# Two transformer blocks on one core: order of the router products, and expert selection over all groups at once

### What does this kernel compute?

```python
def hier_moe(x, rg_w, rg_b, re_w, re_b, w_gate, w_up, w_down):
    lg = jnp.einsum('td,dg->tg', t, rg_w) + rg_b
    g_hot = jax.nn.one_hot(jnp.argmax(lg, -1), N_GROUPS)
    p_top = jnp.sum(jax.nn.softmax(lg, -1) * g_hot, -1, keepdims=True)
    le = jnp.einsum('td,gde->tge', t, re_w) + re_b
    le = jnp.einsum('tge,tg->te', le, g_hot)
    top_v, top_i = lax.top_k(le, 2)
    w_sel = jax.nn.softmax(top_v, -1)
    gate_e = jnp.sum(jax.nn.one_hot(top_i, 8) * w_sel[..., None], 1)
    gate = g_hot[:, :, None] * (p_top * gate_e)[:, None, :]
    for g in range(N_GROUPS):
        h = jax.nn.silu(einsum('td,edf->tef', t, w_gate[g])) * einsum('td,edf->tef', t, w_up[g])
        y = y + jnp.einsum('tef,efd->td', h * gate[:, g, :, None], w_down[g])

def first_block(...):
    for l in range(2):
        x = layer_norm(DEEPNORM_ALPHA * x + hybrid_mixer(x, ...), ln1_g[l], ln1_b[l])
        x = layer_norm(DEEPNORM_ALPHA * x + hier_moe(x, ...), ln2_g[l], ln2_b[l])
```

### Which lines change?

In the ring of PSUM banks and on PE, the router products of tile 0 now come ahead of the turns of tile 1. On DVE the best and second-best expert are found in all four groups side by side while the group is picked, and the group's mask is applied afterwards. DVE also writes a zero block, the sum for tile 0 and the sum of both tiles next to each other (`ranked`, laid over `DG`), so that PE's rank product is two matrix products of 96 columns instead of five of 32.

```diff
--- before.py
+++ after.py
@@ -158,8 +158,8 @@
             keys += [("ada", u), ("o", u)]
     keys += [("oT", t, h) for t in range(TT) for h in range(2)]
     keys += [("mix", n, t) for n in range(2) for t in range(TT)]
-    keys += [("x2T", t, h) for t in range(TT) for h in range(2)]
-    keys += [("rout", t) for t in range(TT)]
+    for t in range(TT):
+        keys += [("x2T", t, h) for h in range(2)] + [("rout", t)]
     for n, k in enumerate(keys):
         r.plan(k, n % 8)
     r.plan(("rank",), 7)
@@ -253,7 +253,6 @@
         WA = [sb(f"WA{h}", [P, 4, 2, 4, EH]) for h in range(2)]
         WC = sb("WC", [P, 4, 2, D])
         M12 = sb("M12", [P, 2, TT, NEXP])
-        MS = sb("MS", [P, TT, NEXP])
         OV = sb("OV", [P, 4, NEXP])
         RS = sb("RS", [P, 2, TT, NEXP])
         RSEL = sb("RSEL", [P, 2, TT, NEXP])
@@ -264,6 +263,8 @@
         IDC = SELT[0:1].rearrange("p t n -> p (t n)").rearrange("p (j e) -> p j e", j=16)
         SELG = sb("SELG", [P, TT, PAIR], F32R)
         DG = sb("DG", [P, 2, 2, TT, P])
+        ranked = DG[:].rearrange("p a s t n -> p (a s t n)")[:, 0:5 * NEXP].rearrange("p (b e) -> p b e", e=NEXP)
+        MS, MS2 = ranked[:, 0:2], ranked[:, 2:5]
         ROW = sb("ROW", [P, 4, SEQ])
         SG = [sb(f"SG{s}", [P, EH]) for s in range(2)]
         H = [sb(f"H{s}", [P, 2, P]) for s in range(2)]
@@ -570,11 +571,8 @@
                 pe.wait_ge(hot_rdy, l + 1)
                 r.claim(pe, key, l)
                 before, ones = RC[:, MC_LT:MC_LT + P], RC[:, MC_ONE:MC_ONE + P]
-                nc.tensor.matmul(out[:, 0:NEXP], before, MS[:, 0, :], start=True, stop=True)
-                nc.tensor.matmul(out[:, NEXP:2 * NEXP], before, MS[:, 1, :], start=True, stop=False)
-                nc.tensor.matmul(out[:, NEXP:2 * NEXP], ones, MS[:, 0, :], start=False, stop=True)
-                for t in range(TT):
-                    last = nc.tensor.matmul(out[:, 2 * NEXP:3 * NEXP], ones, MS[:, t, :], start=(t == 0), stop=(t == 1))
+                nc.tensor.matmul(out[:, 0:3 * NEXP], before, ranked[:, 0:3].rearrange("p b e -> p (b e)"), start=True, stop=False)
+                last = nc.tensor.matmul(out[:, 0:3 * NEXP], ones, ranked[:, 2:5].rearrange("p b e -> p (b e)"), start=False, stop=True)
                 r.fill_done(last, key)
 
             def gather(l, j):
@@ -761,8 +759,8 @@
                     pe.wait_ge(x_ready, 2 * TT * l + TT + t + 1)
                     for h in range(2):
                         turn(l, ("x2T", t, h), [X[:, t, (4 * h + j) * P:(4 * h + j + 1) * P] for j in range(4)])
-                pe.wait_ge(consts_in, (l + 1) * 16 * 9)
-                for t in range(TT):
+                    if t == 0:
+                        pe.wait_ge(consts_in, (l + 1) * 16 * 9)
                     for h in range(2):
                         r.read(pe, ("x2T", t, h), l)
                     dense(l, ("rout", t), [XT[:, k, t * P:(t + 1) * P] for k in range(KT)],
@@ -1052,20 +1050,6 @@
                     O[:, t, c0:c0 + 256].rearrange("p (h d) -> p h d", h=4), src.rearrange("p (h d) -> p h d", h=4),
                     bc(ST[:, 24:28], 2, HD), ALU.mult), key)
 
-            def first_max(dst, src, n, at):
-
-                mx = ST[:, 28:30]
-                nc.vector.tensor_reduce(mx, src, AX, ALU.max)
-                v.drain()
-                nc.vector.tensor_tensor(dst, src, bc(mx, 2, n), ALU.is_equal)
-                v.drain()
-                nc.vector.tensor_tensor(dst, dst, bc(c["ramp"][:, 0:n], 1, TT), ALU.mult)
-                v.drain()
-                nc.vector.tensor_reduce(ST[:, 30:32], dst, AX, ALU.max)
-                v.drain()
-                nc.vector.tensor_tensor(dst, dst, bc(ST[:, 30:32], 2, n), ALU.is_equal)
-                v.drain()
-
             def gathered(l, j, half):
 
                 key = ("ga", j, half)
@@ -1260,6 +1244,7 @@
                         if n == 1:
                             layer_norm(l, 1, t)
 
+                nc.vector.memset(MS2[:, 0, :], 0.0)
                 v.wait_ge(consts_in, (l + 1) * 16 * 9)
                 for t in range(TT):
                     key = ("rout", t)
@@ -1268,30 +1253,58 @@
                 v.drain()
                 lg, le = RT[:, 0, :, 0:GROUPS], RT[:, 0, :, GROUPS:]
                 ghot = RT[:, 2, :, 0:GROUPS]
-                first_max(ghot, lg, GROUPS, 3)
-                nc.vector.tensor_tensor(RT[:, 1, :, 0:GROUPS], lg, bc(ST[:, 28:30], 2, GROUPS), ALU.subtract).then_inc(rexp_in, 1)
-
-                le4 = le.rearrange("p t (g e) -> p t g e", g=GROUPS)
-                sel4 = RT[:, 3, :, 0:NEXP].rearrange("p t (g e) -> p t g e", g=GROUPS)
-                nc.vector.tensor_tensor(sel4, le4, bc(ghot, 3, EXP_PER), ALU.mult)
-                v.drain()
-                les = RT[:, 4, :, 0:8]
-                nc.vector.tensor_reduce(les, RT[:, 3, :, 0:NEXP].rearrange("p t (g e) -> p t e g", g=GROUPS), AX, ALU.add)
-                v.drain()
-                hot1, hot2 = RT[:, 4, :, 8:16], RT[:, 4, :, 16:24]
-                first_max(hot1, les, 8, 3)
-                nc.vector.tensor_copy(ST[:, 16:18], ST[:, 28:30])
-                nc.vector.scalar_tensor_tensor(les, hot1, TAKEN, les, ALU.mult, ALU.add)
-                v.drain()
-                first_max(hot2, les, 8, 3)
-                nc.vector.tensor_tensor(ST[:, 18:20], ST[:, 28:30], ST[:, 16:18], ALU.subtract).then_inc(rexp_in, 1)
+                gmax, gone = ST[:, 28:30], ST[:, 30:32]
+
+                def by_group(ap):
+                    return ap.rearrange("p t (g e) -> p t g e", g=GROUPS)
+
+                def of_group(c0):
+                    return ST[:, c0:c0 + TT * GROUPS].rearrange("p (t g) -> p t g", t=TT)
+
+                le4, hot1, hot2, rest = by_group(le), by_group(RT[:, 3, :, 0:NEXP]), by_group(RT[:, 4, :, 0:NEXP]), by_group(RT[:, 5, :, 0:NEXP])
+                best1, best2, one_of = of_group(40), of_group(48), of_group(56)
+                ramp8 = bc(bc(c["ramp"][:, 0:EXP_PER], 1, GROUPS), 1, TT)
+                nc.vector.tensor_reduce(gmax, lg, AX, ALU.max)
+                nc.vector.tensor_reduce(best1, le4, AX, ALU.max)
+                v.drain()
+                nc.vector.tensor_tensor(ghot, lg, bc(gmax, 2, GROUPS), ALU.is_equal)
+                nc.vector.tensor_tensor(hot1, le4, bc(best1, 3, EXP_PER), ALU.is_equal)
+                v.drain()
+                nc.vector.tensor_tensor(ghot, ghot, bc(c["ramp"][:, 0:GROUPS], 1, TT), ALU.mult)
+                nc.vector.tensor_tensor(hot1, hot1, ramp8, ALU.mult)
+                v.drain()
+                nc.vector.tensor_reduce(gone, ghot, AX, ALU.max)
+                nc.vector.tensor_reduce(one_of, hot1, AX, ALU.max)
+                v.drain()
+                nc.vector.tensor_tensor(ghot, ghot, bc(gone, 2, GROUPS), ALU.is_equal)
+                nc.vector.tensor_tensor(hot1, hot1, bc(one_of, 3, EXP_PER), ALU.is_equal)
+                v.drain()
+                nc.vector.scalar_tensor_tensor(rest, hot1, TAKEN, le4, ALU.mult, ALU.add)
+                nc.vector.tensor_tensor(RT[:, 1, :, 0:GROUPS], lg, bc(gmax, 2, GROUPS), ALU.subtract).then_inc(rexp_in, 1)
+                v.drain()
+                nc.vector.tensor_reduce(best2, rest, AX, ALU.max)
                 v.wait_ge(arow_st, l * 64 + 64)
                 v.nop(nofuse=True)
-                for s, hot in enumerate((hot1, hot2)):
-                    nc.vector.tensor_tensor(M12[:, s].rearrange("p t (g e) -> p t g e", g=GROUPS),
-                                            bc(ghot, 3, EXP_PER), bc(hot, 2, GROUPS), ALU.mult)
-                v.drain()
-                nc.vector.tensor_tensor(MS[:], M12[:, 0], M12[:, 1], ALU.add).then_inc(hot_rdy, 1)
+                nc.vector.tensor_tensor(by_group(M12[:, 0, 0:1]), bc(ghot[:, 0:1], 3, EXP_PER), hot1[:, 0:1], ALU.mult)
+                nc.vector.tensor_tensor(by_group(M12[:, 0, 1:2]), bc(ghot[:, 1:2], 3, EXP_PER), hot1[:, 1:2], ALU.mult)
+                v.drain()
+                nc.vector.tensor_tensor(hot2, rest, bc(best2, 3, EXP_PER), ALU.is_equal)
+                nc.vector.tensor_tensor(best1, best2, best1, ALU.subtract)
+                v.drain()
+                nc.vector.tensor_tensor(hot2, hot2, ramp8, ALU.mult)
+                nc.vector.tensor_tensor(best1, best1, ghot, ALU.mult)
+                v.drain()
+                nc.vector.tensor_reduce(one_of, hot2, AX, ALU.max)
+                nc.vector.tensor_reduce(ST[:, 18:20], best1, AX, ALU.add).then_inc(rexp_in, 1)
+                v.drain()
+                nc.vector.tensor_tensor(hot2, hot2, bc(one_of, 3, EXP_PER), ALU.is_equal)
+                v.drain()
+                nc.vector.tensor_tensor(by_group(M12[:, 1]), bc(ghot, 3, EXP_PER), hot2, ALU.mult)
+                v.drain()
+                nc.vector.tensor_tensor(MS[:], M12[:, 0], M12[:, 1], ALU.add)
+                nc.vector.tensor_tensor(MS2[:, 1, :], M12[:, 0, 0, :], M12[:, 1, 0, :], ALU.add)
+                v.drain()
```

(1 more changed line is left out.)

### What does the profiler show before the change?

The page is one execution under the profiler, slowest core; times in us unless marked ns, Lnnn a source line. Parts: engine busy times, 40 slices in busy tenths (PEclk is TensorE's granted clock), DMA queues, the critical chain, the costliest instruction groups (busy, mean ns, idle before and its releaser), DMA issues.

```text
span 2408.1 us, 31776 instructions
## 1 busy us (share of the span) xinstructions
PE 2084.8 (87%) x11874; PEld 1442.0 (60%) x11874; DVE 1189.2 (49%) x2156; ACT 656.8 (27%) x1217; POOL 165.8 (7%) x155
## 2 busy tenths in 40 slices
PE   5998788888998747886998779999989997998997
PEld 2477432334586412323787668888867786865896
DVE  1045321112063401215738678666677786845766
ACT  1054210011252200112423121111125545632332
POOL 1000200001001100002442100000000000000000
PEclk9999799999998878998899889999989998999999
DMA  5459699984469578983322032222212234324553
GB/s 185 143 178 333 215 385 411 400 335 125 148 224 308 210 292 343 402 327 141 87 76 91 15 121 89 105 105 101 82 62 97 79 124 140 134 76 140 193 183 115
DMA packets 154032, 440.51 MB, mean 183 GB/s; under 512 B 12368, under 2 KB 14848, under 8 KB 145552
## 3 DMA queue, kind: packets, MB, share of 16 engines
q1 hardware_dynamic: 145216, 414.88, 46.6%
q0 software_dynamic: 8656, 23.50, 3.3%
HBM read 534.65 MB, written 1.21 MB: 223 GB/s over the span
## 4 chain that ended last, share of the span: by engine, by line
PE 38%; DVE 8%; ACT 3%; DVEq 3%; issue 1%; DMA 1%; ACTq 0%; SPq 0%; POOL 0%; POOLq 0%
PE bank L1995 22%; PE bank L2086 11%; PE bank L2137 4%; DVE ARENA L3067 1%; PE bank L2000 1%; ACT ARENA L2617 1%; DVE ARENA L2900 1%; DVE UT L2701 1%; DVEq L2703 0%; DVE XLO L2704 0%; DVEq L2691 0%; ACT ARENA L2394 0%; DVE UL L2704 0%; DVE XA L2692 0%; DMA W<-in_ffn_w 0%
## 5 line engine op out<-in xcount | busy, mean ns | idle before, releaser
L478 PE MATMUL bank<-WD,XT 128*128 128x512 f32 (+1 forms) x576 | 244.1, 586 | 6.9 <-ACT XT L797 5.0
L618 PE MATMUL bank<-WA,XG 128*32 128x512 f32 x1536 | 185.2, 626 | 74.7 <-DMA WA<-in_expert_w_up 62.9
L2427 ACT ACTIVATE WPH<-W 128x1024 fp32r<-128x1024 f32 x128 | 135.2, 1060 | 407.1 <-PE bank L1995 209.5
L478 PEld LDWEIGHTS bank<-WD,XT 128*128 128x128 f32 x576 | 111.0, 194 | 137.5 <-issue 130.0
L1995 PE MATMUL bank<-UH,WPH 128*128 128x512 f32 (+1 forms) x512 | 174.1, 340 | 6.8 <-DVE UL L2704 3.2
L1995 PE MATMUL bank<-UH,WPL 128*128 128x512 f32 (+1 forms) x512 | 172.8, 337 | 0.0
L1995 PE MATMUL bank<-UL,WPH 128*128 128x512 f32 (+1 forms) x512 | 172.7, 337 | 0.0
L618 PEld LDWEIGHTS bank<-WA,XG 128*32 128x32 f32 x1536 | 47.8, 114 | 201.2 <-issue 122.0
L2742 DVE TENSOR_TENSOR WPL<-W,WPH 128x1024 fp32r<-128x1024 f32 x128 | 153.6, 1220 | 17.6 <-ACT WPH L2427 17.5
L2086 PE MATMUL bank<-WPH,MHH 128*128 128x512 f32 x384 | 149.5, 389 | 0.0
L2086 PE MATMUL bank<-WPL,MHH 128*128 128x512 f32 x384 | 149.5, 389 | 0.0
(11 more groups left out here) (410 smaller groups left out, 3773.8 us busy)
## 6 DMA issues: line engine op xcount, KB each, us to landing
WA<-in_expert_w_gate SPq DMA_DIRECT2D x32, 2048.0 KB
WA<-in_expert_w_up SPq DMA_DIRECT2D x32, 2048.0 KB
WC<-in_expert_w_down SPq DMA_DIRECT2D x32, 2048.0 KB
W<-in_ffn_w SPq DMA_DIRECT2D x64, 1024.0 KB, 6.7
WD<-in_ada_w SPq DMA_DIRECT2D x48, 1024.0 KB, 7.1
WA<-in_expert_w_gate SPq DMA_DIRECT2D x64, 512.0 KB
WA<-in_expert_w_up SPq DMA_DIRECT2D x64, 512.0 KB
WC<-in_expert_w_down SPq DMA_DIRECT2D x32, 1024.0 KB
```

The lines of the kernel that those rows point to most:

```text
L478: last = nc.tensor.matmul(bank[r.bank(key)][:, 0:n], lhs[k], rhs[k], start=(k == 0), stop=(k == len(lhs) - 1))
L618: last = nc.tensor.matmul(bank[r.bank(key)][32 * g:32 * g + 32, :], xg[:, 4 * part + k, col:col + 32], WA[part][:, g, :, k, :], start=(par ...
L2427: nc.scalar.activation(piece_view(WPH, q), piece_src(i, q), ACT.Copy).then_inc(hi_done, 1)
```

### How fast was the old version?

| what | value |
|---|---|
| time, median of 3 runs | 2406.72 us (2405.45 to 2408.42) |
| profiled execution, own time | 2409.64 us |
| profiled execution, span | 2408.1 us |
| granted clock of TensorE, mean | 0.941 |
| PE busy | 2084.8 us, 87% |
| PEld busy | 1442.0 us, 60% |
| DVE busy | 1189.2 us, 49% |
| ACT busy | 656.8 us, 27% |
| DMA | 440.51 MB, mean 183 GB/s |

### What was expected?

The prediction took routing as one unhidden chain through PE and DVE, its savings reaching the end. Router 2.8, selection 0.7 and ranks 1.3 us make 4.8 per layer, 9.6 in two: 2397.1 us, range 2393.0 to 2401.5.

### Faster or slower?

Run time stayed within half a per cent, down by 0.24%.

| | before | after |
|---|---|---|
| time, median of 20 runs each | 2407.82 us (2402.37 to 2418.97) | 2403.10 us (2399.22 to 2411.54) |
| ratio, 95% interval | | 0.9976 (0.9966 to 0.9985) |
| profiled execution: own time; span | 2409.64 us; 2408.1 us | 2407.22 us; 2405.6 us |
| granted clock, mean | 0.941 | 0.941 |
| PE busy; PEld busy | 2084.8; 1442.0 us | 2083.8; 1437.7 us |

The changed kernel is faster: 0.9976 of 2407.82 us is 5.8 us less (3.6 to 8.2); the two medians differ by 4.7 us. The two spans differ by only 2.5 us, because each is one execution out of a spread of 12 us and more. Every instruction that was changed lies in it.

What follows compares the result with a forecast made beforehand.

Steps and rivals of the forecast that it cites:

- That the routing's saving reaches the end: Expert stage behind routing: its weight stream moves with the routing, so what the chain saves should reach the end.
- Router: Tile 0's 16 passes move into PE's 3.96 us idle time before tile 1's turns: 2.8 us saved per layer.
- Selection: DVE's choice of experts: 15 dependent steps of 0.36 us instead of 21, 5.4 us for 6.15, 0.7 saved per layer.
- Ranks: PE's rank products: two products, four passes, instead of five, ten passes; six passes of 215 ns, 1.3 us saved per layer.
- way to slower: Expert products: clock rises later, first quad's 64 passes at half clock, costing 16.4 us, 2413.5 us; slower by over 0.2%: 0.03.
- The rival, that only the clock moved: Experiments' theory B: time moved because TensorE's half-clock (1.2 GHz) stretches fell elsewhere, in the mixer too; no chance given.

### Why the forecast had the way right and the size too large

The main cause of the measured outcome: the chain of routing, on which PE and DVE wait for each other, got shorter by 3.39 us in layer 1 and 2.16 us in layer 2, 5.55 us together; the time fell by 5.8 us (3.6 to 8.2). The forecast had the mechanism and the way, with 4.8 us per layer, 9.6 in all, and 2397.1 us. The time of 2403.1 us lies outside its range of 2393.0 to 2401.5. A small part of that distance is not the change's: the kernel before took 2407.82 us in these runs, where 2406.72 had been measured. The steps that failed are the router's and the selection's terms, which were too large, and the gather, which the sum left out though it became 0.33 and 0.79 us longer.

**That the routing's saving reaches the end: right, as far as the noise lets one see.** The stretch meant here and below runs from PE's first turn of tile 0 to its first expert product. The expert stage's wait for weights behind it is unchanged (37.5 us in the second layer's experts, 37.4 before). A larger saving reached the end too: with PE's waits filled with unread products and GpSimd's second subtraction left out, the stretches of the changed kernel are 16.2 us shorter than those of the kernel before without these edits (67.37 to 51.14), and the time fell by 20.2 us (14.7 to 25.8). That 5.55 and 5.8 us agree so closely is in part luck, as the first is read from one execution of each kernel.

**Router, counted as 2.8 us per layer: mis-sized, measured 2.30 and 1.52 us.** The forecast started from 2.5 us and added something for a clock that PE's new work might keep up. The reverse was seen. In the changed kernel the clock was at half by tile 1's turns in both layers: its eight turns take 1.94 us, where layer 2 before had needed 1.17, and the copies and the 16 passes behind them start later by that; the passes themselves take 3.62 us, where 3.44 were counted. Before, the clock fell that early in layer 1 only (turns in 1.94 us), which is the layer that gained more. With unread products that held the clock through the turns and the router in both kernels, the router's share is 0.8 us per layer (the bias addition to tile 1's logits comes 9.60 and 8.82 us after the start of the stretch). The Trainium skill, page "TensorE: Matmul & The Clock Gate", section "What's actually happening", says that the throttled clock is the default and that activity releases it; by that rule, the filled kernels agree, as the clock in their stretches reads 0.82 to 1.00, against 0.59 to 0.64 in those without filling. The new order alone does not. It puts 16 passes into PE's wait of 3.96 us, and yet tile 1's turns took 1.94 us in all six layers of the three traces with the new order and at most one unread product ahead of them. In the three traces with the old order and no filling they took 1.06 to 1.94 us, and 1.94 in two of six layers. Why the clock falls earlier with the new order stays open.

**Selection, 0.7 us per layer: the steps were right, but a pause was left out; measured 0.34.** The forecast set 15 steps of 0.36 us, 5.4 us, against a measured total of 6.15 us. The diff has these 15 dependent steps, from the bias addition to the last of the sums that the merged rank products need. They took 5.77 us, because DVE stands idle for 0.43 us ahead of its first comparison, about 0.35 more than between its other steps; the profile shows nothing that it waits for. Without the 0.35 us the 15 steps take 5.42. After:

```profile
801.87 0.21 DVE L1268 TENSOR_REDUCE ST<-RT 128x8 f32<-128x64 f32 x1
802.50 0.23 DVE L1270 TENSOR_TENSOR RT<-RT,ST 128x8 f32<-128x8 f32 x1 [0.43 <-issue]
```

The kernel before has the same pause one step later, so the 6.15 us held it and the 15 times 0.36 did not:

```profile
806.01 0.17 DVE L1060 TENSOR_TENSOR RT<-RT,ST 128x8 f32<-128x8 f32 x1
806.61 0.17 DVE L1062 TENSOR_TENSOR RT<-RT,ramp 128x8 f32<-128x8 f32 x1 [0.42 <-issue]
```

The two extra sums for the rank products cost part of what the selection gains: with only the new selection DVE took 5.3 instead of 6.1 us, 0.8 less, and with only the merged rank products 6.45 us, 0.36 more.

**Ranks, 1.3 us: nearly right, measured 1.16.** With six passes fewer, 2.50 became 1.34 us.

**Gather: the missing term, minus 0.33 and 0.79 us.** From the first gather product to the first expert product, the changed kernel takes 7.26 and 7.18 us, before 6.93 and 6.39. The clock in it reads 0.65 and 0.66, before 0.69 and 0.76. Counted from the start of the stretch, the gather starts 3.7 and 3.0 us earlier, but its products go from 0.41 to 0.28 us each, which shows the clock's rise, only 3.0 and 1.2 us earlier. The gathers in the view by windows, before:

```profile
292.39:299.32 6.93, 5.98 (x33) 5.78 (x33) 1.52 (x3) 2.47 (x7) 0.00 (x0) 0.69 0.01 2
819.25:825.64 6.39, 5.43 (x33) 5.24 (x33) 1.52 (x3) 2.47 (x7) 0.00 (x0) 0.76 0.00 0
```

And after:

```profile
294.79:302.05 7.26, 6.31 (x32) 6.11 (x33) 1.52 (x3) 2.46 (x7) 0.00 (x0) 0.65 0.01 2
813.83:821.01 7.18, 6.22 (x33) 6.03 (x33) 1.52 (x3) 2.47 (x7) 0.00 (x0) 0.66 0.01 2
```

DVE and ACT do the same work in them, so the difference is PE's. With unread products ahead of it that held the clock, the gather takes 5.04 to 5.05 us in both kernels. The forecast named a late rise of the clock as its way to slower, and put it into the expert products; it came in the gather, at 1.1 us for both layers instead of 16.4.

The four differences (router 1.8, selection 0.7, ranks 0.3, gather 1.1 us over both layers) make 3.9 of the 4.05 us by which 9.6 exceeds 5.55. The rest lies in DVE's slot arithmetic and selector ahead of the gather, which took 0.07 us per layer longer.

**The parts don't add up.** By their stretches, the order alone brought 0.64 us over both layers, the selection alone 0.97, the ranks alone 2.25, together 3.9 instead of 5.55. Of this the trace shows one reason: with the order alone DVE reaches its first comparison while GpSimd still subtracts, and the comparison takes 0.71 instead of 0.17 us in each layer. In the full change a second reduction and the pause of 0.43 us stand ahead of it, so it starts 0.22 us before GpSimd ends and takes 0.23 us. The rest goes with the clock: with the order alone the gather took 7.6 us. Where exactly the clock falls differs between layers of one execution, so a share of each of these small numbers is chance; whether the order's 0.64 us would hold over many traces stays open.

**The rival, that only the clock moved.** With unread products in PE's waits in both kernels, and GpSimd out of the way of DVE in both, the stretches are 27.3 us before and 25.6 us changed, at clocks of 1.00 and 0.94 before and 0.93 changed. So 1.7 us per layer are left without help from the clock (0.8 router, 0.4 selection, 0.56 ranks). The other 1.1 of the 2.8 us per layer appear only where the clock falls; that passes which left the chain would have run at half clock fits the ranks (1.16 against 0.56 us), and is argued for the router, not shown.

For the time itself the rival is not excluded as a part. The medians of this filled pair differ by 8.8 us, where the stretches give 3.5; with GpSimd left in the way they differ by 5.6, where the stretches give 0.3. Each of these ratios is uncertain by 4 to 6 us, so the rest may be noise, and what it is stays open. In layer 2, from PE's last attention turn to the routing, the four kernels with the new order took 39.5 to 41.0 us and the five with the old order 41.2 to 44.5. In layer 1, ahead of any changed instruction, the same nine kernels took 36.8 to 44.6 without such a division. The mean clock tells the same: it is 0.9425 over the changed kernel's 20 executions, and 0.9402 to 0.9409 over three sets of 13 to 29 executions of the kernel before. The shorter stretch (5.55 us less of the span, at 0.60 to 0.64) makes an estimated 0.0005 of this. The other 0.001, at 2.2 us for each 0.001, would be worth some 2 us of the time, from the change or by chance.

### What carries over to other kernels?

What is taken from a serial chain between two long stages can reach the end, even at some 34 us a layer, where the stage behind gets its weights only as its buffers come free. Set like against like: a measured total holds pauses that a count of steps times their length leaves out. Put the clock of the work behind into the sum too, as it may rise at its own time. Where single executions spread by more than the change, compare a stretch that contains the change, inside each trace, and not the spans.

### What did the runs show of the hardware?

A short DVE operation with two SBUF inputs can be held by GpSimd until the latter's long operation has ended. With tile 0's router products moved ahead in the kernel before, a comparison of 8 elements took 0.71 us instead of 0.17, and with unread products in PE's waits instead 1.58; both ended 0.02 us after GpSimd's subtraction of 2.85 us. DVE operations with one SBUF input (the reduction, the addition with an input in PSUM) ran beside it at 0.16 and 0.20 us. The Trainium skill, page "SBUF — State Buffer", section "SBUF: two separate sides", says that the port pair shared by the two engines is "an **exclusive lock**, not a bandwidth split", that a VectorE operation with two SBUF inputs needs it against a GpSimd operation that reads SBUF, and that whoever starts first has it for the whole instruction; by that rule, the traces agree.

Filling PE's waits in routing with 19 products per layer that nobody reads made the kernel before faster by itself, by 8.7 us (4.3 to 13.0), with the clock in the stretch at 0.94 instead of 0.60 to 0.64.

The run-to-run spread goes with the clock. Among the 20 runs of the changed kernel the five with a mean granted clock of 0.941 took 2407.0 us on average, and the five with 0.944 took 2400.4 us: 2.2 us for each 0.001.
